# Small broadcast loads put behind the first weight unit, an opening by token blocks, and less warming in the router

**Profile.** One profiled execution on the slowest core, in us unless ns is written; L12 is line 12 of the kernel. 1 busy time (PEld: TensorE's weight loads), 2 busy tenths in 40 slices (PEclk: granted clock), 3 DMA queues, 4 the chain that ended last, 5 costly groups with the idle time before them and its releaser, 6 DMA issues.

```text
span 1416.7 us, 19240 instructions
## 1 busy us (share of the span) xinstructions
PE 1392.8 (98%) x7194; PEld 1179.7 (83%) x7194; DVE 1126.6 (80%) x1008; ACT 956.3 (68%) x880; POOL 39.1 (3%) x50
## 2 busy tenths in 40 slices
PE   9999999999999999999999999999999999999996
PEld 8998888879988888888888888888888888888874
DVE  4647655575667988888888888888888888889997
ACT  4655544455655777777777777777777777778774
POOL 1200000000001100000000000000000000000200
PEclk9999999999999999999999999999999999999998
DMA  9915555544156999999999999999999999999950
GB/s 364 339 72 212 204 183 198 184 149 179 61 208 271 419 421 420 422 400 368 376 393 377 373 399 373 373 382 377 373 377 391 377 375 396 371 372 371 388 241 31
DMA packets 64643, 444.85 MB, mean 314 GB/s; under 512 B 7416, under 2 KB 7440, under 8 KB 13008
## 3 DMA queue, kind: packets, MB, share of 16 engines
q1 hardware_dynamic: 59904, 425.75, 77.0%
q0 software_dynamic: 4544, 18.14, 3.5%
q10 hardware_dynamic: 144, 0.27, 0.1%
HBM read 431.54 MB, written 12.59 MB: 314 GB/s over the span
## 4 chain that ended last, share of the span: by engine, by line
PE 93%; DVE 4%; ACT 2%; DMA 1%; issue 0%; SPq 0%; DVEq 0%; ACTq 0%
PE ps L534 26%; PE ps L536 26%; PE ps L535 26%; PE ps L591 6%; PE ps L592 3%; PE ps L948 2%; DVE wlo L1335 1%; PE ps L652 1%; ACT whi L1041 1%; PE ps L708 1%; DMA raw<-w_dense 1%; PE ps L561 0%; PE ps L906 0%; PE ps L679 0%; PE ps L541 0%
## 5 line engine op out<-in xcount | busy, mean ns | idle before, releaser
L1335 DVE TENSOR_TENSOR wlo<-raw,whi 128x2048 fp32r<-128x2048 f32 x398 | 909.7, 2291 | 185.6 <-ACT whi L1041 184.1
L1041 ACT ACTIVATE whi<-raw 128x2048 fp32r<-128x2048 f32 x398 | 762.2, 1918 | 228.6 <-PE ps L536 224.8
L534 PE MATMUL ps<-whi,xt 128*128 128x512 f32 (+1 forms) x1144 | 441.4, 386 | 3.1 <-DVE wlo L1335 1.7
L536 PE MATMUL ps<-whi,xt 128*128 128x512 f32 (+1 forms) x1144 | 434.3, 380 | 0.0
L535 PE MATMUL ps<-wlo,xt 128*128 128x512 f32 (+1 forms) x1144 | 434.0, 379 | 0.0
L534 PEld LDWEIGHTS ps<-whi,xt 128*128 128x128 f32 x1144 | 215.4, 188 | 47.1 <-DVE wlo L1335 6.4
L536 PEld LDWEIGHTS ps<-whi,xt 128*128 128x128 f32 x1144 | 215.3, 188 | 41.4
L535 PEld LDWEIGHTS ps<-wlo,xt 128*128 128x128 f32 x1144 | 215.6, 188 | 38.4
L534 PE MATMUL ps<-whi,hth 128*128 128x512 f32 x464 | 181.6, 391 | 0.5 <-DVE wlo L1335 0.5
L536 PE MATMUL ps<-whi,htl 128*128 128x512 f32 x464 | 180.9, 390 | 0.0
L535 PE MATMUL ps<-wlo,hth 128*128 128x512 f32 x464 | 180.6, 389 | 0.0
(11 more groups left out here) (252 smaller groups left out, 846.1 us busy)
## 6 DMA issues: line engine op xcount, KB each, us to landing
raw<-w_moe SPq DMA_DIRECT2D x336, 1024.0 KB, 7.2
raw<-w_dense SPq DMA_DIRECT2D x62, 1024.0 KB, 4.8
x_slots<-hth POOLq DMA_DIRECT2D x16, 256.0 KB, 9.8
raw<-vec_rows POOLq DMA_DIRECT2D x4, 1024.0 KB, 6.9
y_rows<-work SPq DMA_DIRECT2D x8, 512.0 KB, 8.5
biasb<-x_slots POOLq DMA_DIRECT2D x7, 512.0 KB, 8.2
x<-x_in SPq DMA_DIRECT2D x2, 512.0 KB, 5.2
raw<-w_dense SPq DMA_DIRECT2D x2, 512.0 KB, 10.0
```

The costliest lines, as they stand in the source:

```text
L534: mm(o, lh, rh, start=start, stop=False)
L536: return mm(o, ll, rh, start=False, stop=stop)
L1041: A(unit(whi, j), raw[:, slot * UNIT:(slot + 1) * UNIT], ACT.Copy).then_inc(hi_rdy, 1)
L1335: dve.tensor_tensor(unit(wlo, j), raw[:, slot * UNIT:(slot + 1) * UNIT], unit(whi, j).bitcast(F32), ALU.subtract).then_inc(lo_rdy, 1)
```

**Timings so far.**

- median of 3 runs: 1421.19 us (1419.94 to 1421.67)
- profiled execution, its own time: 1418.44 us
- its span in the profile: 1416.7 us
- PE busy: 1392.8 us (98%)
- VectorE (DVE) busy: 1126.6 us (80%)
- ScalarE (ACT) busy: 956.3 us (68%)
- PE's share of the chain that ended last: 93%
- HBM traffic: 314 GB/s over the span
- granted TensorE clock, mean of the span: 0.994

**Reference program.**

```python
# layer 0
h = jnp.dot(x, w_in)                       # x is 256 x 1024, w_in 1024 x 2312
qa, ka, va, qb, kb, vb, fb = jnp.split(h, cuts, axis=-1)
log_f = log_sigmoid(fb + b_forget)
oa = sliding_window_sink_attention(qa, ka, va, sinks, alibi_slopes(A_HEADS))
ob = forgetting_attention(qb, kb, vb, log_f)
x = layer_norm(ALPHA * x + jnp.dot(jnp.concatenate([oa, ob], -1), w_out), g1, b1)
x = layer_norm(ALPHA * x + swiglu(x, w_gate, w_up, w_down), g2, b2)
# layer 1
x = layer_norm(ALPHA * x + odd_mixer(x, ...), g1, b1)
logits = jnp.dot(x, w_router)              # 256 x 8
top_logit, top_e = lax.top_k(logits, 2)
gate = softmax(top_logit)
ffn = sum over the two chosen experts of gate * swiglu(x, w_gate[e], w_up[e], w_down[e])
x = layer_norm(ALPHA * x + ffn, g2, b2)
```

**Modification.** Five loads on GpSimd's queue, which broadcast small vectors to 128 partitions, wait for the first unit's second half. In the opening ScalarE and VectorE split the two tiles of token block 0, then the first half unit, then the two tiles of token block 1, then the second half unit; TensorE waits for the tiles of token block 1 only when it comes to that block. The warming of the opening goes from 7 to 4 dummy matmuls. In the router the warming of 8, 4, 3 and 8 dummy matmuls becomes none, 2, none and 4; part 2 of the gather of token block 0 comes after the positions of block 1; the two matmuls that count the tokens of each expert come after the gather; and the positions of block 0 are formed after step 5 of the logits of block 1, not after step 3.

```diff
--- before.py
+++ after.py
@@ -90,8 +90,8 @@
     TR_BEFORE.append(TR_BEFORE[-1] + (2 * (_qblk + 1) if _kind != "C" or _map == 1 else 0))
 
 
-WARM_START, WARM_FIRST, WARM_NORM = 9, 7, 12
-WARM_ROUTE = (8, 4, 3, 8)
+WARM_START, WARM_FIRST, WARM_NORM = 9, 4, 12
+WARM_ROUTE = (2, 4)
 
 
 def hidden_after(what, c):
@@ -461,6 +461,7 @@
 
         @block.gpsimd
         def _(pool):
+            pool.wait_ge(loaded[0], 16)
             pool.dma_start(snk[:, 0, :], sinks.partition_broadcast(P)).then_inc(small_in, 16)
             pool.dma_start(snk[:, 2, :], b_forget.partition_broadcast(P)).then_inc(small_in, 16)
             pool.dma_start(lam_in, lam_rows[0:3].partition_broadcast(P)).then_inc(small_in, 16)
@@ -599,6 +600,8 @@
                     for kt in range(KT):
                         if (k, tb, kt) == (0, 0, KT // 2):
                             pe.wait_ge(lo_rdy, 1)
+                        if (k, tb, kt) == (0, 1, 0):
+                            turned(0, 3)
                         t = slice(tb * P, tb * P + P)
                         r = three(ps[bank][:, tb * 256:tb * 256 + n], xth[:, kt, t], xtl[:, kt, t],
                                   h[:, kt, 0:n], l[:, kt, 0:n], kt == 0, kt == KT - 1)
@@ -781,8 +784,9 @@
 
             pe.wait_ge(zeroed, 1)
             keep_warm(WARM_START, 5, htmp[:, 0:P])
-            turn(0)
+            turn(0, wait=False)
             keep_warm(WARM_FIRST, 5)
+            turned(0, 1)
             project(0, [256] + 7 * [None] + [256, 256])
             even_end()
             turn(2, wait=False)
@@ -843,7 +847,7 @@
                         pe.wait_ge(xth_rdy, 4 * 5 + 2 * tb + kt // 4 + 1)
                     r = mm(ps[4 + tb][:, 0:N_EXP], xt_plain[tb][:, kt, :], wr[:, kt, :],
                            start=kt == 0, stop=kt == KT - 1)
-                    if tb == 1 and kt == 3:
+                    if tb == 1 and kt == 5:
                         pe.wait_ge(sel_rdy, 1)
                         mm(ps[6][:, 0:8], tri, chosen[:, 0, :], start=True, stop=True).then_inc(pos0_ps, 1)
                 r.then_inc(lg_ps, 1)
@@ -860,25 +864,22 @@
                     r.then_inc(xt_ps, 1)
 
             pe.wait_ge(tables_in, 2 * 16)
-            keep_warm(WARM_ROUTE[0], 3)
             turn_router(0)
             logits(0)
             pe.wait_ge(ye_rdy, 1)
             clear_part(0)
             clear_part(1)
-            keep_warm(WARM_ROUTE[1], 1)
+            keep_warm(WARM_ROUTE[0], 1)
             turn_router(1)
             logits(1)
 
             mm(ps[4][:, 256:264], ones, chosen[:, 0, :], start=True, stop=False)
             pe.wait_ge(oh0_rdy, 1)
-            for q in range(3):
+            for q in range(2):
                 gather_part(q, 0)
             pe.wait_ge(sel_rdy, 2)
             mm(ps[4][:, 256:264], tri, chosen[:, 1, :], start=False, stop=True).then_inc(pos_ps, 1)
-            mm(ps[7][0:1, 0:8], ones[:, 0:1], chosen[:, 0, :], start=True, stop=False)
-            mm(ps[7][0:1, 0:8], ones[:, 0:1], chosen[:, 1, :], start=False, stop=True).then_inc(cnt_ps, 1)
-            keep_warm(WARM_ROUTE[2], 5)
+            gather_part(2, 0)
 
             def first_gather():
 
@@ -1010,7 +1011,9 @@
                         turn_rows(e + 1)
 
             first_gather()
-            keep_warm(WARM_ROUTE[3], 5)
+            mm(ps[7][0:1, 0:8], ones[:, 0:1], chosen[:, 0, :], start=True, stop=False)
+            mm(ps[7][0:1, 0:8], ones[:, 0:1], chosen[:, 1, :], start=False, stop=True).then_inc(cnt_ps, 1)
+            keep_warm(WARM_ROUTE[1], 5)
             with pe.Fori(0, N_EXP - 1) as e:
                 expert(e)
             expert(N_EXP - 1, True)
@@ -1165,9 +1168,10 @@
             act.dma_start(con[:, :], cst).then_inc(c_in, 16)
             act.wait_ge(c_in, 16)
             A(lam[:, 0:1], con[:, 0:1], ACT.Copy)
-            turned(0)
+            turned(0, (0, 1))
             act.wait_ge(first_in, 16)
             A(whi[:, 0, 0:UNIT // 2], raw[:, 0:UNIT // 2], ACT.Copy).then_inc(first_hi, 1)
+            turned(0, (2, 3))
             act.wait_ge(loaded[0], 16)
             A(whi[:, 0, UNIT // 2:UNIT], raw[:, UNIT // 2:UNIT], ACT.Copy).then_inc(hi_rdy, 1)
             split(1)
@@ -1509,10 +1513,12 @@
             dve.memset(htmp[:, 0:P], 0.0).then_inc(zeroed, 1)
             link(dve.memset(eps[:, :], EPS))
             dve.wait_ge(c_in, 16)
-            turned(0)
+            turned(0, (0, 1))
             for part, ready, done in ((slice(0, UNIT // 2), first_hi, first_lo), (slice(UNIT // 2, UNIT), hi_rdy, lo_rdy)):
                 dve.wait_ge(ready, 1)
                 dve.tensor_tensor(wlo[:, 0, part], raw[:, part], whi[:, 0, part].bitcast(F32), ALU.subtract).then_inc(done, 1)
+                if ready is first_hi:
+                    turned(0, (2, 3))
             split(1)
             split(2)
             for k in range(N_DENSE):
```

**After the run.** About level: a run takes 0.32% less time than it did.

The kernel with the change took 1414.65 us (median of 7 runs, 1413.87 to 1417.49), the kernel before 1419.94 us on the same chip (7 runs, 1418.55 to 1421.67). The ratio is 0.9968, with a 95% interval of 0.9959 to 0.9978: faster by 3.1 to 5.8 us. The profiled execution of the kernel after is its slowest of the seven, 1417.49 us with a span of 1415.6 us, so its span understates the gain.

A forecast was written before the change was run, and what follows sets the result against it. TensorE, busy for 98% of the span, was taken to set the end. Gains of 0.8 us in the opening and 2.85 in the router, less 0.2 for the clock, gave 3.4 us: 1417.8 us, range 1415.8 to 1420.4.

The forecast's parts named there:

- the 0.8 us for the opening: Opening: late broadcasts land both halves sooner; net of block 1's tiles and half clock, 0.8 us gained.
- The 2.65 us for the router: Router: fewer dummies and earlier positions sum to 2.85 us, less 0.2 for a moved half-clock stretch.
- Step one: Opening queues: broadcasts lose about 0.8 MB, or 1.9 us; without them the halves land near 9 and 11 us.
- Step two: Opening: block 1's tiles between the halves make the second half's low part ready at about 14 us, against 15.05.
- Step three: Opening: TensorE idles some 3 us before the first product, so more of that product runs at half clock.
- Step four: Router: 2.85 us from fewer dummies and earlier positions; 0.2 off because the 3.4 us half-clock stretch may move.
- the 0.9 us for the earlier positions: Router: block 0's early gather in two parts instead of three frees the positions sooner, another 0.9 us.
- 1.3 and 0.65 us for them: Router dummies: without eight, block 1 is 1.3 us earlier; the last eight ran 0.65 us past the gathered tokens' split.

**Why the prediction was right on the direction and wrong on the size.**

**Main cause.** The gain is the wait ahead of the five broadcast loads. With that one line added to the kernel before and nothing else, it took 1415.31 us against 1419.62 (ratio 0.9968, 0.9957 to 0.9980), the ratio that the whole change has (0.9968, 0.9959 to 0.9978). The forecast was 3.4 us of gain, of which 0.8 in the opening and 2.6 in the router; it is 3.1 to 5.8 us, and nearly all of it is in the opening. The direction was right. The time, 1417.8 us with a range down to 1415.8, was not: 1414.65 us. 1.25 us of that miss is the kernel before, which read 1419.94 us in the comparison and 1421.19 in the three runs that the forecast started from.

The term that failed is the 0.8 us for the opening: by itself the new opening gave 4.0 us (1415.66 against 1419.62). The 2.65 us for the router failed the other way: by itself it gave 1.0 us (1418.66 against 1419.62). That the total of 3.4 us lies as near to the measured one as it does is luck, as the two errors partly cancel.

**Step one, the queues' lost time: right in kind, too small.** The forecast took 1.9 us from the rates while the broadcasts land, and put the landing of the two halves at about 9 and 11 us. With the loads late, the rates from 4 to 10 us were 415, 422 and 434 GB/s; before they were 336, 242 and 215. That is 0.96 MB, or 2.3 us. In the kernel after, the first half was split at 7.74 us instead of 11.11, 3.4 us earlier, and the second at 9.65 instead of 12.73. The rest of the 3.4 us, about 1.1, is what was moved before the first half was complete: 2.66 MB by 11.11 us in the kernel before (the sum over its windows), 2.15 MB by 7.74 us in the kernel after. Of this half megabyte up to 0.2 MB are the broadcasts themselves, and the other 0.3 MB or more are transfers issued later that got ahead of the first half's last packets. The forecast counted only rate, as if all packets landed in the order of issue.

Leaving early only the two smallest broadcasts, 4 KB each, kept the rate at 155 GB/s from 6 to 8 us, and 0.68 MB, or 1.6 us, was lost against the kernel with all five late. With two of the five loads and 4% of their bytes, 0.68 of the 0.96 MB and 1.7 of the 3.6 us of landing time were still lost. So the cost does not go by the bytes. Whether it goes by the number of loads, or of their small pieces, is not shown: two fifths fits the landing time and not the lost rate. This kernel was not faster than the one before (ratio 1.0001, 0.9992 to 1.0010). The Trainium skill, "DMA: Bandwidth & Descriptors", section "Measured (HBM→SBUF, 128 partitions, SWDGE, issued from GpSimd)", has 0.68 us of DMA time for a 4 KB load and calls transfers under 64 KB descriptor-dominated. By its figure two would cost an estimated 1.4 us; this case's trace is near it, with 1.6. All five at no less than that figure would cost an estimated 3.4 us or more, and the rates show 2.3, so the loads of this case do not add up in that way. The same page of the Trainium skill, section "Queues, rings and completion order", says that each DMA engine goes round its queues packet by packet. No run here shows that, but it would let small packets of one queue hold up the big ones of another.

**Step two, the tiles between the halves: right in kind, mis-sized.** The new opening splits x's second token block between the two halves of the unit. The forecast therefore had the low part of the second half ready at about 14 us, 1 us sooner than before (15.05), and this bounded its 0.8 us. It was ready at 12.39, 2.7 us sooner, and TensorE did stop for it, for 0.57 us. What the forecast did not see is that this order then brings nothing: with the wait ahead of the broadcasts alone the first product started 0.76 us later than with the whole new opening (10.87 against 10.11), never stopped, and the router began at 428.22 us against 428.27. The medians were 1415.31 and 1415.66 us.

**Step three, the clock in the opening: wrong sign.** The forecast had TensorE idle for 3 us before the first product and more of it at half clock. The halves came so early that it was idle for 1.4 to 1.8 us, and the granted clock stayed at 1.00 in all three profiles with late broadcasts. In the profile of the kernel before it was at 0.5 from 10.7 to 14.1 us, and of the four other profiles with early broadcasts three had such a stretch in the opening; the fourth, with fewer dummies in the router, had its clock at 1.00 there and fell to 0.5 at 320 us instead. The forecast counted the clock as a cost here, and it was rather a gain. Runs of the kernel before with a mean clock of 0.996 averaged 1418.17 us, those at 0.993 1420.66; with the wait alone all six runs had 0.996 and 1415.33 us on average. So some 2.8 us of the gain are earlier work, and the other 1.5 us or so go with the higher clock.

**Step four, the router's 2.85 us less 0.2 for the clock: both mis-sized.** The router part alone gave 1418.66 against 1419.62 us, a gain of 1.0 us, with a ratio of 0.9996 (0.9987 to 1.0005), so that no gain at all is not excluded. At an equal mean clock of 0.993 its runs were 2.1 us below those of the kernel before (1418.58 against 1420.66), so the 2.85 us were some 0.7 too many. But the mean clock went from 0.9944 to 0.9930, and that took 1.1 us where the forecast took off 0.2. The term that is not borne out is the 0.9 us for the earlier positions: the new order with the old dummies gave a ratio of 1.0002 (0.9994 to 1.0011) and was no faster at an equal clock (1418.70 against 1418.17 at 0.996). The dummies carry what there is: fewer of them with the old order gave 0.9993 (0.9984 to 1.0002), and 1418.36 against 1420.61 us at an equal clock of 0.993, where the forecast had 1.3 and 0.65 us for them.

The profile of the kernel after shows where the clock took it back: 0.66, 0.76 and 0.50 in three windows from 434 to 446 us, against 1.00, 0.84 and 0.73 before, and 18.71 us for a router that took 18.63. It reached the positions of block 1 in 11.67 us instead of 13.53 and lost this in the gather behind them, which it ran at half clock (7.04 us against 5.10 up to the first expert product). The forecast said that the half-clock stretch may move rather than go; it grew, from 3.4 to 10.2 us.

The Trainium skill, "TensorE: Matmul & The Clock Gate", "Part 1: The HAM clock gate", says that how much of a kernel's start runs before the clock rises varies from run to run of the same kernel. This case shows a like thing over the whole kernel: the kernel before had mean clocks of 0.993 to 0.996 in 27 runs, whose times spread over 5.0 us. Between 0.993 and 0.996 the averages differ by 2.5 us (1420.66 and 1418.17), so the clock is only part of that spread.

**What stays open.** Whether the router part brings anything beside the new opening: the whole change (0.9968) and the opening alone (0.9973) have intervals that overlap. At an equal mean clock of 0.995 two runs of the whole change average 1414.0 us and four of the opening alone 1416.2, but the mean clock of the whole change is lower (0.9937 against 0.9956), and the runs are few. Which instructions of the router let the clock fall was not isolated; with the old warming and the new order one execution spent 10.2 us there at half clock.

**What to carry to other kernels.**

Ahead of the load that the first product waits for, put nothing that spreads a few bytes over 128 partitions: 8 KB of such loads cost the queues 1.6 us here, and what is needed only later can wait behind the first unit. Dummy matmuls that are taken from a stretch of thin work may not shorten it by their own length; count the saving at an equal clock, and then the clock. A split that starts the first product earlier is worth nothing if the next piece comes no sooner.

**What the runs showed of the hardware.**

- With two broadcasts of 8 numbers to each of 128 partitions, 8 KB in all, the queues moved 351 and 155 GB/s in two windows of 2 us, where they moved 415 and 422 without.
- A transfer issued first can be overtaken: the kernel before had moved 2.66 MB when a half unit was complete that had 1.85 MB issued up to and with it on its own and ScalarE's queue. The five broadcasts on GpSimd's queue are 0.2 MB, so at least 0.6 MB were issued behind it.
- Each half-clock stretch in the profiles lasted 3.4 or 6.8 us, apart from the one at the very end. Their number and place differed between profiled executions even where the code was the same: with one and the same opening the first began at 10.3, 10.7, 15.5 or 320 us, and the changed kernel had one at 317 us that the same opening with the old router did not have. The 27 runs of one kernel spread over 5.0 us, and those with a mean clock of 0.993 were on average 2.5 us slower than those with 0.996.
